# Moving the first sequence's value and key loads ahead of the bias-line copy

## The diff under test

SyncE's queue issues the first sequence's values and keys ahead of the bias-line copy. The values no longer wait for four projection tiles but for the transposes that read the norm vectors (`set_pe` at 1). The keys no longer wait for eight tiles but for the last transposes of x (`x_turned` at 8) and for the steps behind the sums of squares of x (`diag_set` at 3). The waits of the bias lines are the same as before, and all later loads keep their order.

```diff
             sp.dma_start(pages[:, :], a["page_table"].rearrange("(o b) g -> o (b g)", o=1)).then_inc(pt_in, 16)
 
 
-            sp.wait_ge(set_up, 5)
-            sp.dma_start(gonce[:, :], Gsb).then_inc(g_out, 16)
-            sp.wait_ge(g_out, 16)
-            sp.dma_start(gdram[:, :, :], gonce[:, :].unsqueeze(1).broadcast_to([HEADS, P, GW])).then_inc(g_out, 16)
             g = gdram[:, :, :]
...
             sp.wait_ge(pt_in, 16)
             ids = page_ids(0)
-            sp.wait_ge(tile_ready, 4)
+            sp.wait_ge(set_pe, 1)
             for kind in range(2):
                 v_pages(0, kind, range(NPG), ids)
-            sp.wait_ge(tile_ready, 8)
+            sp.wait_ge(x_turned, DT)
+            sp.wait_ge(diag_set, 3)
             for half in range(2):
                 load_k(0, half, ids)
+            sp.wait_ge(set_up, 5)
+            sp.dma_start(gonce[:, :], Gsb).then_inc(g_out, 16)
+            sp.wait_ge(g_out, 16)
+            sp.dma_start(gdram[:, :, :], gonce[:, :].unsqueeze(1).broadcast_to([HEADS, P, GW])).then_inc(g_out, 16)
             for s, (h0, h1) in enumerate(((0, 8), (8, HEADS))):
                 sp.wait_ge(g_out, 32)
                 sp.wait_ge(tile_ready, 20 + 4 * s)
```

## The computation

```python
def layer_forward(x, conv_prev, attend, nrm_a, w_in_l, w_gate_l, w_oa, w_ob, w_o, nrm_f, w_up_l, cw, cb, w_dn):
    B, L, _ = x.shape
    h = rmsnorm(x, nrm_a)
    qa, ka, va, qd, kd, vd = project(h, w_in_l)      # h @ w_in, 1024 x 3072, split in six
    oa, ob = attend(qa, ka, va, qd, kd, vd)          # block-sparse and differential attention,
    ...                                              # with rel_bias by distance; a cached sequence
                                                     # reads its pages of cache_moba_* and cache_diff_*
    x = x + merge(h, oa, ob, w_gate_l, w_oa, w_ob, w_o)
    f, conv_new = conv_ffn(rmsnorm(x, nrm_f), conv_prev, w_up_l, cw, cb, w_dn)
    return x + f, ...
```

## The kernel as it stood

| | before |
|---|---|
| time, median of 3 runs | 617.76 us (614.51 to 620.48) |
| profiled execution: span | 616.7 us |
| PE busy over the span | 567.1 us (92%) |
| DVE, ACT busy | 393.9 us (64%), 245.4 us (40%) |
| DMA moved | 142.06 MB, mean 230 GB/s |
| 22 to 30 us: PE busy, DMA | 8.00 of 8.00 us, 37 GB/s |
| 45.2 to 58 us: PE busy, DMA | 12.80 of 12.80 us, 372 GB/s |
| 71 to 84 us: PE busy, DMA | 11.60 of 13.00 us, 366 GB/s |
| 84 to 101.6 us: PE busy, DMA | 15.58 of 17.60 us, 161 GB/s |

### Profiler output for the unedited kernel

How to read it: one execution, slowest core, us unless ns; L and a number is a source line. 1 busy time by engine, 2 the same in 40 slices (tenths; PEclk the granted TensorE clock), 3 DMA queues, 4 the chain that set the end, 5 groups by cost and what they waited for, 6 DMA issues and landing times.

```text
span 616.7 us, 11654 instructions
## 1 busy us (share of the span) xinstructions
PE 567.1 (92%) x4426; PEld 483.2 (78%) x4426; DVE 393.9 (64%) x822; ACT 245.4 (40%) x537; POOL 62.1 (10%) x160
## 2 busy tenths in 40 slices
PE   5899989899999989879998997999999999799993
PEld 3899988676575665647576775999999999799993
DVE  4752476478686696866547435478788888744433
ACT  5553242433042131330440032475677666634321
POOL 1000002612112111210100000011111111100000
PEclk9999999899999999998999998899999999899997
DMA  8579994889999999999733564044565445273502
GB/s 291 149 254 376 372 303 144 290 284 345 379 380 384 379 383 381 379 385 348 274 102 137 192 217 137 1 137 136 173 202 170 136 145 171 62 231 123 183 1 77
DMA packets 107833, 142.06 MB, mean 230 GB/s; under 512 B 13181, under 2 KB 70665, under 8 KB 107788
## 3 DMA queue, kind: packets, MB, share of 16 engines
q1 hardware_dynamic: 58044, 87.22, 40.4%
q10 hardware_dynamic: 48976, 51.91, 25.5%
q0 software_dynamic: 768, 2.36, 1.2%
HBM read 137.50 MB, written 6.32 MB: 233 GB/s over the span
## 4 chain that ended last, share of the span: by engine, by line
PE 65%; DMA 11%; SPq 9%; DVE 7%; issue 3%; ACT 3%; DVEq 0%
PE ps L599 14%; PE ps L635 8%; PE ps L637 8%; PE ps L636 8%; DMA wbuf<-in_w_in 7%; SPq L463 5%; PE ps L943 4%; PE ps L945 4%; PE ps L944 4%; PE ps L774 3%; DMA arena_k<-in_cache_diff_k 3%; SPq L454 3%; PE ps L810 2%; SPq L446 2%; DVE arena_k L1303 2%
## 5 line engine op out<-in xcount | busy, mean ns | idle before, releaser
L635 PE MATMUL ps<-xhi,whi 128*128 128x288 f32 x328 | 97.2, 296 | 0.0
L636 PE MATMUL ps<-xlo,whi 128*128 128x288 f32 x328 | 96.9, 295 | 0.0
L637 PE MATMUL ps<-xhi,wlo 128*128 128x288 f32 x328 | 96.5, 294 | 0.0
L1303 DVE STREAM_TRANSPOSE arena_k<-arena_k 128x1024 f32<-128x1024 f32 x64 | 75.9, 1221 | 16.1 <-DMA arena_k<-in_cache_diff_k 16.1
L599 PE MATMUL ps<-hT,wbuf 128*128 128x288 f32 x256 | 67.9, 420 | 0.0
L637 PEld LDWEIGHTS ps<-xhi,wlo 128*128 128x128 f32 x328 | 61.8, 189 | 0.0
L636 PEld LDWEIGHTS ps<-xlo,whi 128*128 128x128 f32 x328 | 61.6, 188 | 0.0
L635 PEld LDWEIGHTS ps<-xhi,whi 128*128 128x128 f32 x328 | 61.5, 188 | 0.0
L599 PEld LDWEIGHTS ps<-hT,wbuf 128*128 128x128 f32 x256 | 48.9, 196 | 14.1 <-issue 1.8
L943 PE MATMUL ps<-fhi,dhi 128*128 128x288 f32 x176 | 53.3, 303 | 3.9 <-issue 3.9
L635 PE MATMUL ps<-xhi,phi 128*128 128x288 f32 x168 | 50.2, 299 | 2.9 <-DVE plo L1308 2.7
(11 more groups left out here) (246 smaller groups left out, 1130.1 us busy)
## 6 DMA issues: line engine op xcount, KB each, us to landing
arena_k<-in_cache_moba_k SPq DMA_DIRECT2D x64, 256.0 KB, 7.1
arena_k<-in_cache_diff_k SPq DMA_DIRECT2D x64, 256.0 KB, 9.0
wbuf<-in_w_up ACTq DMA_DIRECT2D x16, 1024.0 KB, 6.5
arena_v<-in_cache_moba_v SPq DMA_DIRECT2D x56, 256.0 KB, 8.4
arena_v<-in_cache_diff_v SPq DMA_DIRECT2D x56, 256.0 KB, 10.5
wbuf<-in_w_down ACTq DMA_DIRECT2D x8, 1408.0 KB, 6.3
wbuf<-in_w_in ACTq DMA_DIRECT2D x8, 1024.0 KB, 13.8
wbuf<-in_w_gate ACTq DMA_DIRECT2D x8, 1024.0 KB, 13.1
```

What stands on the lines that cost most here:

```text
L635: mm(ps[:, q, 0:TOK], high[:, k, :], xhi[:, k, :], start=(k == 0), stop=False)
L636: mm(ps[:, q, 0:TOK], high[:, k, :], xlo[:, k, :], start=False, stop=False)
L637: last = mm(ps[:, q, 0:TOK], low[:, k, :], xhi[:, k, :], start=False, stop=(k == DT - 1))
L1303: v.transpose(keys[:, g, :], keys[:, g, :]).then_inc(k_turned, 1)
```

## Expected

The prediction took TensorE to bound the kernel until 101 us, with DMA mattering only through late weight halves. Removing 2 of 2.7 us of waits from 617.8 us gave 615.8 us, between 612.0 and 620.0 us.

## Timing with the edit

The kernel now needs 0.77% less time.

| | before | after |
|---|---|---|
| time, median of 7 runs | 617.56 us (614.51 to 620.48) | 613.43 us (611.37 to 613.94) |
| ratio after to before | | 0.9923, 95% interval 0.9902 to 0.9943 |
| span of the profiled execution | 616.7 us | 611.5 us |
| PE busy over the span | 567.1 us (92%) | 567.0 us (93%) |
| DMA moved | 142.06 MB, mean 230 GB/s | 142.06 MB, mean 232 GB/s |

The kernel is 0.77% faster by the ratio of the runs, some 4.8 us; the medians differ by 4.1 us. The work is the same; what went is idle time.

What follows compares the result with a forecast made beforehand.

Steps and rivals of the forecast that it cites:

- What bounds the stage: Until 101 us, TensorE working through 24 projection tiles bounds the kernel; DMA matters only where a weight half arrives too late.
- The pages' start: First sequence's value pages, issued from 42.86 us before, would start near 30 us, 13 us earlier, once the page table landed.
- Why they help: In the projection, the early pages' 8.4 MB would use some idle transfer time, so late weight halves meet fewer pages.
- How much is to be won: What TensorE loses in the projection waiting for split weights: four waits, 2.7 us in all.
- How much of it goes: 2 of the 2.7 us; halves landing near 52 us stay contended, the one issued at 52.37 us probably too.
- What follows behind: After the projection, later key loads wait for scoring, so the rest of the program moves forward by the same 2 us.
- The sum: Whole kernel: 617.8 minus 2 gives 615.8 us.
- The way to the other side: Early pages starve halves issued around 28 to 45 us, adding some 7 us of stalls: about 625 us; slower chance 0.06.

## Afterwards

### Why the prediction was right, and which step was off

The main cause of the measured 0.77% (4.8 us, ratio 0.9923, interval 0.9902 to 0.9943): before, the bias copy (2.3 MB) and behind it the first sequence's pages (8.4 MB) shared the DMA engines with the weight halves until about 85 us. The last halves came too late, and TensorE stood at six starts of a tile, which cost 4.4 us in one trace and 5.4 us in another. Of the 4.4 us, 3.2 are three starts that waited for a late half, 0.7 are two starts where VectorE, behind since a late half, needed 3.56 us per tile against TensorE's 3.2, and 0.4 are one start where VectorE had waited for keys that landed late. The changed kernel has no such gap, and its last projection matmul starts at 97.22 us instead of 100.80 and 102.58 us. With only the copy moved behind the pages, which themselves started 1.0 us later than before (43.87 against 42.86 us), the kernel already took 614.38 us, ratio 0.9944 (0.9925 to 0.9963), and all waits for split weights that the profile names were gone. With the new order and the old gates of the loads it took 613.15 us, ratio 0.9933 (0.9910 to 0.9957), so the looser gates aren't needed.

ScalarE's starts on the halves show how the lead went. Beside the pages a half comes every 7.9 to 8.9 us (52.35, 60.23, 69.08, 77.01, 84.89 us in the kernel before; 38.59, 46.44, 54.38, 62.24 us in the changed one), and TensorE uses one up in 6.4 us (two tiles at 3.2 us). So each half that shares with pages costs about 1.5 us of lead or more. In the kernel before the lead was gone by 71 us, with two such halves still to come; in the changed kernel the pages were asked for 15 us earlier, and behind 62.24 us the next two halves came 5.4 and 2.9 us apart, in time.

Point by point:

- *What bounds the stage.* Forecast: TensorE, and DMA only through late weight halves. This held: TensorE's busy time stayed at 567 us, only gaps went.
- *The pages' start.* Forecast: about 30 us. It was 27.59 us.
- *Why they help.* Forecast: the pages' early start relieves the halves; the bias copy appeared only as something the queue waits for. Here the step was incomplete. Putting the copy's own traffic behind the pages was enough for most of the gain without any earlier start (ratio 0.9944). Values early, with the copy between them and the keys, was enough as well (612.86 us, ratio 0.9922), though the copy too went out later there, at 50.30 instead of 36.74 us. Either takes enough load out of the time before the last halves are due; the differences between these two and the whole change are inside the intervals. That early pages alone would pay, with the copy in its old place, no run shows.
- *How much is to be won.* Forecast: 2.7 us, the sum of TensorE's waits for split weights. This term was mis-sized. From start to start of matmuls, the same stretch lost 4.4 us, and 5.4 us in a second trace: two gaps had no such wait beside them, and the time to refill the stream isn't idle time in that view.
- *How much of it goes.* Forecast: 2 us, since the half asked for at 52.37 us would still be late. All of it went: that half took 13.3 us from request to use instead of 16.7 us, the one that ScalarE began on at 84.89 us was there at 78.96 us, the one before it at 70.53 instead of 77.01 us.
- *What follows behind.* Forecast: the rest moves forward by the same amount. Roughly so. From the last projection matmul to the end of the span it is 515.9 and 515.4 us in the two traces of before, 514.3 us after, and 513.8 to 514.3 us in three other runs with the copy behind the values. About 1 us came on top there; what made it is not settled. In the first trace of before the attention took 195.0 us, in a second 192.6, after the change 191.5 us.
- *The sum.* The trace gives 3.6 us by the end of the projection and not 4.4, because in the changed kernel's execution the matmuls kept their slow starting step of 0.24 us until 21.93 us, in the kernel before until 20.14 us. A second trace of before had it until 21.60 us, so it differs between executions of one kernel; against that trace the projection gained 102.58 - 97.22 = 5.4 us, which is just its gaps.
- *The way to the other side.* Forecast: early pages starve the halves asked for at 28 to 45 us, and the time goes to 625 us. In the change as made ScalarE had to wait for the halves asked for at 28.49, 32.08 and 39.96 us (1.4, 2.9 and 4.4 us), but TensorE lost nothing by it. With pages early and the copy running among them from a third queue it did: the half asked for at 40.22 us came at 61.83 us, TensorE stood for 5 us, and the kernel took 620.36 us.

So 613.43 us lay within the range and on the side that was forecast, but the 2 us were less than half of what came (4.1 us by the medians, 4.8 us by the ratio), because the stall was sized too small, and of the two loads taken away from the last halves only one was named.

### What to carry to other kernels

A load that isn't needed for a long while should not stand in a queue ahead of one with a deadline, nor run at the time when another queue's transfers have theirs; here a copy of 2.3 MB that is read only at about 85 us, moved behind the pages, was worth 3.5 us (617.88 to 614.38 us). Size a stall of a matmul stream by the steps from start to start, not by the idle time beside the wait. Before trusting an "early" load, ask for each transfer with a deadline what will be in flight beside it: filling idle DMA time helps only if the halves due in that time still land.

### What the runs showed of the hardware that was not expected

Two queues did not share the DMA engines evenly. With pages in SyncE's queue and weights in ScalarE's, a half of 1 MB came every 7.9 us, which is 133 GB/s, an estimate from the spacing of ScalarE's starts, while all DMA moved 372 GB/s (45.2 to 58 us, changed kernel). So the weights had about a third of the rate. The profile counts 1.0 KB per packet in ScalarE's queue; a page's rows are 2 KB. That the size of the packets sets the shares is not shown.

A third queue cost the weights dearly. In the changed kernel, with the early pages beside it, 1 MB of weights took 14.4 us from request to use (39.96 to 54.38); with the bias copy in GpSimd's queue as well, the same megabyte took 21.6 us (40.22 to 61.83). In both it first stood behind the half before it, used from 46.44 and from 45.37 us. The Trainium skill, page "DMA: Bandwidth & Descriptors", section "Queues, rings and completion order", says that each DMA engine goes round robin between the queues that have work for it. The traces agree as far as it goes: the weights' share fell with one more queue at work (7.9 us from the half before, against 16.5 us); what of this is the third queue and what the copy's bytes, that run can't tell.

GpSimd's memsets stopped VectorE outright. Three small operations of VectorE that took 0.62 us in the kernel before took 11.81 us while GpSimd cleared 96 rows of two buffers, and ended at 21.61 us; two of GpSimd's memsets ran from 9.35 to 14.56 us and from 14.61 to 21.57 us. The Trainium skill, page "SBUF — State Buffer", section "Who interferes with whom", says that VectorE's copies, casts and operations of the kind TENSOR_SCALAR can enter modes in which they contend with GpSimd for a shared pair of ports, and that whichever comes first holds the pair for its whole instruction while the other stands. The trace agrees: these were TENSOR_SCALAR operations, and the last of them ended when the memset did.

A load of 32 of 128 rows was not a quarter of the DMA time: with such page loads DMA stayed at a share of 1.08 and moved 246 GB/s, where full pages had 1.06 and 373 GB/s.
